# Expert v products of a PEER layer: one plain float32 matmul in place of three fp32r passes

**Trace summary.** One profiled execution on the slowest core, in us unless ns is written; L12 is line 12 of the kernel. 1 busy time (PEld: TensorE's weight loads), 2 busy tenths in 40 slices (PEclk: granted clock), 3 DMA queues, 4 the chain that ended last, 5 costly groups with the idle time before them and its releaser, 6 DMA issues. The chain is left out here.

```text
span 2497.8 us, 53756 instructions
## 1 busy us (share of the span) xinstructions
PE 2366.1 (95%) x18157; PEld 2322.9 (93%) x18157; DVE 1360.5 (54%) x2692; ACT 988.7 (40%) x2024; POOL 1250.3 (50%) x938
## 2 busy tenths in 40 slices
PE   6989997999999999999988699969999999999998
PEld 5779997999999999999987699969999999999998
DVE  5533997344445555544449549964444455555444
ACT  5444443323322333335555444433232333333554
POOL 5454997534343333324436659965434434443443
PEclk8989998999998999989999899989988989999999
DMA  4224553433332333335543245534333333333553
GB/s 133 76 80 144 175 169 125 135 109 112 106 110 93 101 103 106 101 102 169 176 150 118 96 160 178 183 110 135 109 109 118 109 110 109 113 114 110 185 185 126
DMA packets 89706, 315.51 MB, mean 126 GB/s; under 512 B 10929, under 2 KB 13490, under 8 KB 89650
## 3 DMA queue, kind: packets, MB, share of 16 engines
q1 hardware_dynamic: 89650, 314.76, 38.5%
HBM read 313.67 MB, written 1.05 MB: 126 GB/s over the span
## 5 line engine op out<-in xcount | busy, mean ns | idle before, releaser
L238 POOL TENSOR_TENSOR wlo<-raw,whi 128x512 fp32r<-128x512 f32 x906 | 1227.1, 1369 | 1171.6 <-ACT whi L232 1162.2
L232 ACT CAST whi<-raw 128x512 fp32r<-128x512 f32 x1186 | 705.9, 620 | 1370.7 <-PE ps L270 751.5
L265 PE MATMUL ps<-xhi,whi 128*128 128x272 f32 (+1 forms) x2616 | 715.5, 301 | 72.1 <-DVE xlo L395 42.2
L266 PE MATMUL ps<-xlo,whi 128*128 128x272 f32 (+1 forms) x2616 | 703.8, 296 | 0.0
L265 PEld LDWEIGHTS ps<-xhi,whi 128*128 128x128 f32 x2616 | 522.1, 200 | 79.2 <-issue 48.7
L266 PEld LDWEIGHTS ps<-xlo,whi 128*128 128x128 f32 x2616 | 524.1, 200 | 0.4
L270 PE MATMUL ps<-xhi,wlo 128*128 128x272 f32 (+1 forms) x2616 | 449.7, 296 | 7.3 <-POOL wlo L238 6.9
L238 DVE TENSOR_TENSOR wlo<-raw,whi 128x512 fp32r<-128x512 f32 x280 | 236.2, 847 | 370.3 <-ACT whi L232 369.4
L1173 PE MATMUL ps<-i_gate,j_hot 128*128 128x64 bf16 x3168 | 411.6, 303 | 0.7 <-DVE i_gate L1187 0.7
L270 PEld LDWEIGHTS ps<-xhi,wlo 128*128 128x128 f32 x2616 | 386.0, 200 | 11.0 <-POOL wlo L238 10.7
L1173 PEld LDWEIGHTS ps<-i_gate,j_hot 128*128 128x128 bf16 x3168 | 376.5, 147 | 5.4 <-DVE i_gate L1187 0.8
(11 more groups left out here) (167 smaller groups left out, 1172.5 us busy)
## 6 DMA issues: line engine op xcount, KB each, us to landing
raw<-in_u SPq DMA_DIRECT2D x256, 512.0 KB, 3.3
raw<-in_v SPq DMA_DIRECT2D x256, 512.0 KB, 3.3
raw<-in_query SPq DMA_DIRECT2D x32, 512.0 KB, 3.4
raw<-in_lru_w SPq DMA_DIRECT2D x24, 512.0 KB, 3.3
raw<-in_mla_down SPq DMA_DIRECT2D x17, 512.0 KB, 3.4
raw<-in_mla_out SPq DMA_DIRECT2D x8, 512.0 KB, 3.8
h<-in_x SPq DMA_DIRECT2D x2, 512.0 KB, 5.5
out<-big SPq DMA_DIRECT2D x8, 128.0 KB
```

What stands on the lines that cost most here:

```text
L232: act.copy(self.mem.whi[:, q % SLOTS, :], self.mem.raw[:, s, e * HW:(e + 1) * HW]).then_inc(self.hi_ready, 1)
L238: eng.tensor_tensor(self.mem.wlo[:, q % SLOTS, :], self.mem.raw[:, s, e * HW:(e + 1) * HW], self.mem.whi[:, q % SLOTS, :].bitcast(F32), AL ...
L265: pe.matmul(out, w, m.xhi[:, x, 0:self.T], start=(x == 0), stop=False)
L266: pe.matmul(out, w, m.xlo[:, x, 0:self.T], start=False, stop=False)
```

**Old kernel.**

| what | before |
|---|---|
| time, two runs | 2495.36 and 2509.9 us, median 2502.63 |
| span of the profiled execution | 2497.8 us |
| TensorE matmul busy | 2366.1 us, 95% |
| VectorE, ScalarE, GpSimd busy | 54%, 40%, 50% |
| TensorE idle just before v products, waiting for the xlo cut (layers 0 and 1 together) | 7.4 us |
| v products: passes of one kind in the trace | 2112, so 6336 in all |
| v stage of layer 0 | from 764.7 to about 1297 us |
| DMA, mean over the span | 126 GB/s |

**Reference program.**

```python
def peer_ffn(h, w_query, sub_keys, u_tab, v_tab):   # 16384 experts, 8 heads, top 16
    ...
        g = jax.nn.softmax(top_s, axis=-1)
        u = u_tab[eidx]
        act = jax.nn.gelu(jnp.einsum('thkd,td->thk', u, xb).astype(jnp.float32))
        w = (g * act).astype(xb.dtype)
        return jnp.einsum('thk,thkd->td', w, v_tab[eidx])
```

**Patch.** The v products read the loaded tile in `raw` and the gated activations directly, as one float32 matmul for each chunk. The cuts of v tiles and of activations are gone from ScalarE, VectorE and GpSimd. TensorE itself waits for the landing of a tile and, once per half, for the gates. A slot of `raw` is now free when the tile's products are done, and the first tiles of the next block (`lru_w`, after layer 0) are loaded by the same rule.

```diff
-    def cut_w_hi(act, n, r):
-
+    def v_slot_free(sp, turn, s):
+        sp.wait_ge(st.done, (turn - 1) * HALVES + 2 * (s + 1))
+
+    def apply_v(pe, turn, s, half, fresh=()):
+
+        pe.wait_ge(st.landed[s], turn * 16 + 16)
+        n = (turn - V0) * UNROLL + s
         i = bass.ds(n, 1) if not isinstance(n, int) else slice(n, n + 1)
-        act.copy(mem.xhi[:, r:r + 1, 0:T], act_w[:, i, :]).then_inc(w_hi_cut, 1)
-
-    def cut_w_lo(dve, n, r):
-        i = bass.ds(n, 1) if not isinstance(n, int) else slice(n, n + 1)
-        dve.wait_ge(w_hi_cut, n + 1)
-        dve.tensor_tensor(mem.xlo[:, r:r + 1, 0:T], act_w[:, i, :], mem.xhi[:, r:r + 1, 0:T].bitcast(F32),
-                          ALU.subtract).then_inc(w_lo_cut, 1)
-
-    def apply_v(pe, turn, s, half, fresh=()):
-
-        pe.wait_ge(w_lo_cut, (turn - V0) * UNROLL + (s + 1))
         fresh = set(fresh)
-        for e in range(2):
-            k = (2 * s + e) % SLOTS
-            st.wait_hi(pe, turn, s, e)
-            for w, x in ((mem.whi, mem.xhi), (mem.whi, mem.xlo), (mem.wlo, mem.xhi)):
-                if w is mem.wlo:
-                    st.wait_lo(pe, turn, s, e)
-                for c in range(DC // 2):
-                    for bank, col, tok, n in pieces[half][e * DC // 2 + c]:
-                        mm = pe.matmul(mem.ps[:, bank, col:col + n], w[:, k, c * P:(c + 1) * P],
-                                       x[:, s, tok:tok + n], start=bank in fresh, stop=False,
-                                       skip_group_check=True)
-                        fresh.discard(bank)
-            mm.then_inc(st.done, 1)
+        for c in range(DC):
+            for bank, col, tok, width in pieces[half][c]:
+                mm = pe.matmul(mem.ps[:, bank, col:col + width], mem.raw[:, s, c * P:(c + 1) * P],
+                               act_w[:, i, tok:tok + width], start=bank in fresh, stop=False, skip_group_check=True)
+                fresh.discard(bank)
+            if c % (DC // 2) == DC // 2 - 1:
+                mm.then_inc(st.done, 1)
...
-            with sp.Fori(V0, END) as turn:
+            for s in range(UNROLL):
+                st.load(sp, V0, s, d["v"][layer][s])
+            with sp.Fori(V0 + 1, END) as turn:
                 for s in range(UNROLL):
-                    st.load(sp, turn, s, tile_of(d["v"][layer], turn - V0, s))
+                    v_slot_free(sp, turn, s)
+                    sp.dma_start(mem.raw[:, s, :], tile_of(d["v"][layer], turn - V0, s)).then_inc(st.landed[s], 16)
             if layer == 0:
-                st.load_ahead(sp, END, d["lru_w"])
+                for s in range(UNROLL):
+                    v_slot_free(sp, END, s)
+                    sp.dma_start(mem.raw[:, s, :], d["lru_w"][s]).then_inc(st.landed[s], 16)
+                for s in range(UNROLL):
+                    sp.wait_ge(st.landed[s], (END + 1) * 16)
...
             for r in range(2):
                 pe.wait_ge(st.free[r], V0 * 2 + 1)
+            pe.wait_ge(gated, NG)
...
             v_turn(V1 - 1, 0, 2 * (TH - 1), LAST_AFTER)
+            pe.wait_ge(gated, 2 * NG)
             v_turn(V1, 1, fresh=[GBANK])
```

More of the change, by code:

```diff
@@ L1142, in peer @@
     hots_ready, scattered, gated = sem("hots_ready"), sem("scattered"), sem("gated")
-    w_hi_cut, w_lo_cut = sem("w_hi_cut"), sem("w_lo_cut")
     TQ, TH = 2 * PH // UNROLL, HALF // UNROLL
@@ L1263, in _ @@
                         st.cut_lo(pool, turn, s, e)
-            with pool.Fori(U1, V1) as turn:
+            with pool.Fori(U1, V0) as turn:
                 for q in (0, 2, 3, 4, 6, 7):
-                    st.cut_lo(pool, turn, q // 2, q % 2)
-            with pool.Fori(V1, END) as turn:
-                for q in (2, 3, 6, 7):
                     st.cut_lo(pool, turn, q // 2, q % 2)
@@ L1287, in load_gelu, with take_act @@
                 act.activation(mem.unread[:, k:k + 1], mem.con[:, 0:1], ACT.Gelu_apprx_tanh)
-            def take_act(turn):
+            def take_act(turn, last=False):
                 for s in range(UNROLL):
                     st.wait_product(act, turn, s)
-                    st.cut_hi(act, turn + (s + 2) // UNROLL, (s + 2) % UNROLL)
+                    if not last or s + 2 < UNROLL:
+                        st.cut_hi(act, turn + (s + 2) // UNROLL, (s + 2) % UNROLL)
                     act.activation(act_w[:, bass.ds((turn - U0) * UNROLL + s, 1), :], st.bank(s).unsqueeze(1),
@@ L1304, in _ @@
             act.wait_ge(chosen, SPREADS)
-            with act.Fori(U1, V0) as turn:
+            with act.Fori(U1, V0 - 1) as turn:
                 take_act(turn)
[L1308 to L1330, removed]
+            take_act(V0 - 1, last=True)
             for k, c in enumerate(h_order):
@@ L1429, in scatter_turn @@
                 for s in range(UNROLL):
-                    if s % 2 == 0:
+                    if half == 0 and s % 2 == 0 and not (last and s == 2):
                         st.cut_lo(dve, turn + (s + 2) // UNROLL, (s + 2) % UNROLL, 1)
-                    if half == 1 and not last:
-                        cut_w_lo(dve, (turn - V0) * UNROLL + (s + 4), s)
                     if s in after:
@@ L1452, in _ @@
             scatter_half(0, U1, V0 - 1)
-            for s in range(UNROLL):
-                cut_w_lo(dve, s, s)
             scatter_half(1, V0, V1 - 1)
[L1456 to L1471, removed]
             for k, c in enumerate(h_order):
```

**After the run.** The kernel now needs 5.0% more time.

The changed kernel takes 2640.04 us (2632.42 and 2647.66) against 2502.63 us before: ratio 1.0503, 95% interval 1.0389 to 1.0617. It is slower by 137 us, where 167 us were forecast; the time lies 2 us under the low end of the range, and one of its two executions inside it.

The account below looks back on a forecast made before the run. TensorE was taken to bound the v stages. Layer 0's 83 and 3 us plus layer 1's 79 us made 165 us at full clock, about 174 us stretched; 2503 + 174 - 5 gave about 2670 us, range 2642 to 2695.

Parts of the forecast that it names:

- That TensorE is the path and the side engines are not: v stages: TensorE, busy in all 281 us, sets the time; work of ScalarE, VectorE and GpSimd is off the path.
- The pace of a plain product, taken from the sum of squares and the score products: v products: one float32 product is two records, 0.458 us for 272 columns and 0.431 us for 256.
- The fp32r passes that they replace: v products: three removed passes were priced at 0.372 us for 272 columns and 0.354 us for 256.
- The chunk that is split in layer 0: Layer 0 v products: the split ones were to add some 3 us, beside 83 us for 960 other products.
- The added work is stretched alike: v halves: at the earlier granted clock, 0.91 and 0.97, the added 165 us were to become about 174 us.
- The starts and the reload: Starting v halves without the two cuts gives back some 5 us; the layer's tail should hide the next block's later reload.
- The strongest way to the other side: v products: 272-column records at 0.124 us would save about 0.12 us per product, near 2260 us; chance of faster 0.02.

**Why the prediction was wrong in size and right in direction.**

The change made the kernel slower by 137 us (2502.63 to 2640.04 us) because TensorE, the engine that bounds the v stages (the products of the mixer's v tiles), needs longer for one plain float32 product than for three fp32r passes. A plain product is two records in the profile. In the halves that hold v products alone, a product of 272 columns takes 2 x 0.229 = 0.458 us and one of 256 columns 0.432 us. Three fp32r passes took 0.377 and 0.355 us there: (195.0 - 2.1) and (184.4 - 2.6) us for 512 products, with what the first passes, at the lower clock, lost taken off (in layer 0 the first six groups of four took 5.17 us, later ones 0.505 us each). At the full clock that is about 150 us more over the four v halves: 30.7, 41.9, 38 and 39.3 us, first and second half of layer 0 and then of layer 1. (In the first half of layer 1 pairs of tiles went from 5.68 or 5.79 us to 6.92.) The forecast had 165 us.

**That TensorE is the path and the side engines are not: right.** The change took 398 us of work from ScalarE, 415 from GpSimd and 354 from VectorE, and the time rose. With three fp32r passes kept and the casts and subtractions shrunk to 8 columns, the kernel took 2519.6 us, 1.0046 times the kernel before (0.997 to 1.0122).

**The pace of a plain product, taken from the sum of squares and the score products: right.** Forecast were 0.458 and 0.431 us, measured 0.458 and 0.432. The fp32r passes that they replace were put a little too cheap, at 0.372 and 0.354 us for three; the second halves show 0.377 and 0.355. That a record pays for its columns was tested: on 208 columns the v halves without bf16 products fell from 234.8 and 221.1 to 181.0 and 182.4 us, with as many weight loads. The Trainium skill agrees in "FP8 and Floating Point Precision", section "TensorE Precision Notes": true FP32 takes four passes through the array. Here 272 columns, four times, with one column in each period of 2.4 GHz, are 0.453 us, an estimate; the trace has 0.458.

**The chunk that is split in layer 0: mis-sized.** The forecast gave the first half of layer 0 41.5 us at the full clock (38.5 for unsplit chunks and 3 for the split ones). Pairs of tiles went from 6.65 to 7.61 us, which is 30.7 us. Most of the miss of 11 us lies in the price of the kernel before: its passes over a chunk split in 240 and 32 columns stretched a tile to 3.32 us, where six groups of unsplit passes take 3.03. A tile with plain products takes 3.77 us with the split (18 records), and 16 records at 0.229 would be 3.67. The split costs 0.30 us a tile with fp32r and 0.10 with plain products, so for these chunks the change saved time where the forecast had it cost 3 us. No row stood behind that term.

**"The added work is stretched alike" by the clock: wrong, and this is the step that failed.** The forecast took the granted clock of the kernel before (0.91 and 0.97) as a property of the stage and added 9 us. But the clock answers to what TensorE does. It rose with the change in every v half, from 0.91 to 0.98 in the first half of layer 0. Against the price at the full clock the halves came out about 29 us shorter: 16.6, 2.1, 8 and 2.6 us, some 2.6 us of it by less idle time and the rest by the clock. The second halves began with 4.5 and 5.6 us at the lower level before, and with none after.

That the quiet side engines did not do it is shown for the first half of layer 0: with them quiet and the fp32r passes kept, the clock stayed at 0.91 and the half at 337.7 us. That the work of TensorE does it is shown by two changes of that work. With only one eighth of the bf16 products in the first halves, one fall of the clock began in the first half of layer 0 of the kernel with fp32r passes, and 18 with all of them; in the kernel with plain products it was none and 5. In that half with fp32r passes VectorE and GpSimd were busier than with all the bf16 products (217.1 and 133.1 of 232.8 us, not 175.9 and 123.5 of 337.3), and the clock was 0.98 all the same. And with the v products of the changed kernel cut to 208 columns, the clock was 0.89 in that half, and 0.904 to 0.917 over each of eight executions, though ScalarE and GpSimd did nothing in it; the changed kernel had 0.943 and 0.939.

How much of the 29 us another execution would give back stays open. In the run on 208 columns the same order of work with the same times lost the clock in 19 of 29 pairs of tiles in layer 0 and in 8 of 31 in layer 1. For the first half of layer 1 the cause stays open altogether: the kernel with casts and subtractions of 8 columns had nearly as high a clock there (0.95) as the changed one (0.96), so its 8 us may be a difference between executions.

**The starts and the reload: right.** They were to give back 5 us, and TensorE waits 3.5 us ahead of the v products, not 7.4. The later loads of the next block hid in the tail: from the end of the v products of layer 0 to the first fp32r product of the next block it is 11.10 us before and 11.08 after.

The forecast was 165 + 9 - 5 us. The two profiled executions read 150 - 29 = 121 us in the v stages, as their windows show, and 12 us more in stages whose code is the same, 133 in all; between the medians it is 137. Those 12 us go with more time at the lower clock (208 us before, 250 after, up to and between the v stages). The same stages varied by as much between runs of kernels that do not differ there: up to the v products 762.0 to 806.0 us, between the v stages 702.0 to 715.8 us. So they are not put down to the change, and it is luck that they brought the total nearer to the forecast.

The strongest way to the other side, plain records of 272 columns at the fp32r pace of 0.124 us, did not happen: they run at 0.229.

**What to carry to other kernels.**

Three fp32r passes over high and low parts beat one plain float32 matmul here, 0.377 against 0.458 us at 272 columns, as long as other engines can make the parts off the critical path. Sparing those engines the work is worth nothing where TensorE is the limit. Price a replacement from the same kernel's own rows of that kind of matmul, start to start, and price narrow pieces by themselves: a split of a chunk in 240 and 32 columns cost 0.30 us a tile with one kind of pass and 0.10 with the other. Don't carry the clock of a stage over to a changed stage: see which blocks of TensorE's work lose the clock, and give the change a term with either sign.

**What the hardware showed that was not expected.**

- In the first halves nearly every fall of the clock began within 1 us of the end of a bf16 group. In layer 0 it cost fp32r passes 1.4 us (8.06 us for a pair, not 6.65) and plain float32 ones 1.7 us (9.30, not 7.61).
- The granted clock fell in stretches where TensorE was hardly ever idle (334.86 of 337.30 us busy, clock 0.91). With plain float32 of 272 columns between the bf16 groups it was 0.98 there and with 208 columns 0.89, but 0.95 in layer 1 with the same 208 columns. The Trainium skill, "TensorE: Matmul & The Clock Gate", section "HAM oscillation — how this bites in real kernels", ties the falls of its kernel to waits in which TensorE is idle; here they come without such waits, and the measurement decides. In the section "What's actually happening" the same page has two levels of this clock and none between them, and these traces agree.
- A narrow piece holds up the fp32r passes behind it. In the trace of the kernel before, a pass of 32 columns starts at 813.149 us, the next one, of 272 columns, at 813.178 and the one behind that at 813.386: 0.208 us later, where 0.126 us is the pace. With plain products the same split cost a tile only 0.10 us.
